# Mixer of a hybrid decoder layer: VectorE weighs x for the chunk state, and late in a slot does the pooling means and dt's bias ahead of evictions of transposed rows

## The edit

xw is written by VectorE in two halves of 768 columns, one after the second mix and one after the third, in place of one GpSimd operation of 1536 columns. Late in the slot the pooling mean goes ahead of the first eviction of transposed rows, and dt's bias ahead of the second. The waits follow.

```diff
@@ state_mm(e, c, jj), TensorE
-            wait(e, ssd_pool, c, "xw")
+            wait(e, ssd_dve, c, "xw", jj)
@@ chan_tok, ScalarE (and the same in chunk_scales and in a late load of rows)
-            wait(e, ssd_pool, 2 * t - 3, "xw")
+            wait(e, ssd_dve, 2 * t - 3, "xw", 1)
@@ VectorE
+        def weigh_x(e, c, jj):
+            if not is_chunk(c):
+                return
+            t, j = c // 2, c % 2
+            n = H // 2
+            wait(e, ssd_dve, t, "w2")
+            wait(e, chan_act, t, "tok", 2 if jj else 1)
+            wait(e, ssd_mm, c - 1, "state", jj)
+            e.tensor_tensor(xw[:, jj * 768:(jj + 1) * 768].rearrange("p (h d) -> p h d", h=n),
+                            x_tok[t % 2][:, j, jj * 768:(jj + 1) * 768].rearrange("p (h d) -> p h d", h=n),
+                            heads(w2[t % 2][:, j * H + jj * n:j * H + (jj + 1) * n], n),
+                            ALU.mult).then_inc(*ssd_dve.did(c, "xw", jj))
@@ VectorE, one slot
                 mix(e, c, 1)
+                weigh_x(e, c, 0)
                 state_step(e, c, 0)
                 gated(e, c, 0)
                 mix(e, c, 2)
+                weigh_x(e, c, 1)
                 y_off(e, c, 2)
...
-                hn_evict(e, c + 4, 0)
                 window_mean(e, c, 1)
                 window_mean(e, c, 3)
-                hn_evict(e, c + 4, 1)
+                hn_evict(e, c + 4, 0)
                 dt_bias_add(e, c)
                 smp_vector(e, c, "dt")
+                hn_evict(e, c + 4, 1)
                 dt_sums(e, c)
@@ GpSimd
-        def weigh_x(e, c):
...
-            e.tensor_tensor(xw[:].rearrange("p (h d) -> p h d", h=H), x_tok[t % 2][:, j, :].rearrange("p (h d) -> p h d", h=H),
-                            heads(w2[t % 2][:, j * H:(j + 1) * H], H), ALU.mult).then_inc(*ssd_pool.did(c, "xw"))
@@ GpSimd, one slot
                 decay_state(e, c)
-                weigh_x(e, c)
                 state_terms(e, c, 1)
```

More of the change, by code:

```diff
@@ L1417, in chunk_scales @@
             wait(e, ssd_act, t, "sm")
-            wait(e, ssd_pool, c - 3, "xw")
+            wait(e, ssd_dve, c - 3, "xw", 1)
             e.tensor_tensor(w2[t % 2][:], sm[t % 2][:, 1, :], dt_tok[t % 2][:], ALU.mult).then_inc(*ssd_dve.did(t, "w2"))
@@ L2079, in _ @@
                     wait(e, ssd_mm, NCH - 3, "ydiag", 5)
-                    wait(e, ssd_pool, NCH - 3, "xw")
+                    wait(e, ssd_dve, NCH - 3, "xw", 1)
                     e.dma_start(out=xrow[NCH + 3], in_=x2s[384:512, :]).then_inc(*xrow_ld[2].did())
```

## The computation

```python
acum = jnp.cumsum(dtc * a, axis=2)
decay = jnp.exp(jnp.where(causal, acum[:, :, :, None] - acum[:, :, None], -jnp.inf))
cb = jnp.einsum('bclgn,bcsgn->bclsg', cc, bc)
mix = cb[..., None] * decay * dtc[:, :, None]
y_diag = jnp.einsum('bclsgr,bcsgrp->bclgrp', mix, xc)
decay_to_end = jnp.exp(acum[:, :, -1:] - acum)
chunk_states = jnp.einsum('bclgn,bclgr,bclgrp->bcgrpn', bc, decay_to_end * dtc, xc)   # x weighed for the state
h = exp(acum[:, :, -1]) * h + chunk_states
...
m_g = win_sum / cnt - v            # pooling means over 2, 4, 8, 16 positions; then m_g @ pool_w[g]
```

## The kernel as it stood

| | before |
|---|---|
| median of 3 runs | 1249.53 us (1246.66 to 1249.89) |
| profiled execution, its own time | 1249.9 us |
| span of its slowest core | 1248.3 us |
| spans of the 8 cores | 1235.4 to 1248.3 us |
| busy in the span: TensorE, VectorE, ScalarE, GpSimd | 88%, 71%, 68%, 36% |
| busy in 400 to 700 us of the span (mixer) | 264.0, 242.2, 227.2, 127.7 of 300 us |

### Its profile

How to read it: one execution, slowest core, us unless ns; L and a number is a source line. 1 busy time by engine, 2 the same in 40 slices (tenths; PEclk the granted TensorE clock), 3 DMA queues, 4 the chain that set the end, 5 groups by cost and what they waited for, 6 DMA issues and landing times. The chain is left out here.

```text
span 1248.3 us, 30271 instructions; the slowest of 8 cores (1235.4 to 1248.3 us)
## 1 busy us (share of the span) xinstructions
PE 1093.1 (88%) x8103; PEld 647.8 (52%) x8103; DVE 888.4 (71%) x1687; ACT 843.3 (68%) x1864; POOL 451.5 (36%) x923
## 2 busy tenths in 40 slices
PE   3278878888998888989897889999999899989996
PEld 2156556666666666666564434444445344545542
DVE  2237778888888888888776439936993699268852
ACT  3178768787787778778786158846884588467731
POOL 4112444455344453554354048502550264013300
PEclk9979989999999999999999899999999999989999
DMA  9671292222212121122169759613002300221012
GB/s 161 122 98 34 45 164 74 73 77 85 76 47 86 53 94 69 53 77 78 52 132 180 147 133 161 110 68 135 1 1 84 119 1 2 85 77 35 2 46 85
DMA packets 55690, 100.66 MB, mean 81 GB/s; under 512 B 8065, under 2 KB 35641, under 8 KB 55412
## 3 DMA queue, kind: packets, MB, share of 16 engines
q0 software_dynamic: 20640, 30.07, 16.6%
q1 hardware_dynamic: 34166, 65.64, 16.1%
q10 hardware_dynamic: 718, 3.02, 0.8%
HBM read 104.09 MB, written 25.76 MB: 104 GB/s over the span
## 5 line engine op out<-in xcount | busy, mean ns | idle before, releaser
L2477 PE MATMUL ps<-hnA,WA 128*128 128x512 bf16 x1408 | 311.8, 382 | 8.4 <-DVE hnA L2242 6.0
L2235 DVE SCALAR_TENSOR_TENSOR A<-R,vecB,A 128x512 f32<-128x512 f32 x352 | 243.8, 748 | 36.3 <-ACT A L2381 29.7
L2477 PEld LDWEIGHTS ps<-hnA,WA 128*128 128x128 bf16 x1408 | 136.8, 98 | 172.6 <-issue 14.6
L1464 DVE SCALAR_TENSOR_TENSOR Acc<-Rst,vecA,Acc 128x256 f32<-128x256 f32 x384 | 172.3, 514 | 53.7 <-ACT Acc L1051 43.2
L2364 POOL COPY halo<-R 128x2 f32<-128x2 f32 x176 | 85.0, 483 | 285.3 <-ACT R L2380 279.2
L490 PE MATMUL ps<-hnA,WA 128*128 128x256 bf16 x1280 | 172.3, 282 | 10.8 <-ACT Acc L1051 9.7
L2290 PE MATMUL ps<-w_dn_sb,actT 128*128 128x512 bf16 x704 | 155.3, 379 | 1.8 <-DVE actT L2226 1.8
L490 PEld LDWEIGHTS ps<-hnA,WA 128*128 128x128 bf16 x1280 | 124.6, 101 | 39.3 <-issue 16.4
L2380 ACT ACTIVATE R<-ps 128x512 f32<-128x512 f32 x176 | 105.2, 598 | 55.6 <-PE ps L2477 42.3
L2381 ACT ACTIVATE A<-ps,vecB 128x512 f32<-128x512 f32 x176 | 136.2, 774 | 0.0
L1820 POOL COPY Rst<-halo 128x3 f32<-128x3 f32 x128 | 30.7, 242 | 275.1 <-DVE Acc L1464 259.6
(11 more groups left out here) (263 smaller groups left out, 1926.6 us busy)
## 6 DMA issues: line engine op xcount, KB each, us to landing
WA<-w_up POOLq DMA_DIRECT2D x10, 1024.0 KB, 19.4
xres<-x_p SPq DMA_DIRECT2D x16, 512.0 KB, 5.0
x2s<-xres SPq DMA_DIRECT2D x16, 512.0 KB, 2.8
WA<-x2s SPq DMA_DIRECT2D x16, 512.0 KB, 4.2
y_p<-WA SPq DMA_DIRECT2D x16, 512.0 KB, 2.7
xin<-x_p SPq DMA_DIRECT2D x14, 512.0 KB, 4.4
Hs<-st_ssm SPq DMA_DIRECT2D x48, 128.0 KB, 2.1
ssm_s<-Hs SPq DMA_DIRECT2D x48, 128.0 KB, 1.7
```

The costliest lines, as they stand in the source:

```text
L1464: e.scalar_tensor_tensor(Acc[n % 6], Rst[n % 4][:, k:k + T1], cw(k, CONV_ORDER[n % 16]), Acc[n % 6], ALU.mult, ALU.add).then_inc(*conv_dve ...
L2235: e.scalar_tensor_tensor(At(half, fc), Rt(half, fc)[:, k:k + T2], fw(k, cc), At(half, fc), ALU.mult, ALU.add).then_inc(*up_dve.did(t, fc, ...
L2477: m = e.matmul(ps[:, 2 * half + fc % 2, :].rearrange("p (a b) -> p a b", a=2), w_up_of(kc, cc), hnA[:, :, kc, :], start=kc == 0, stop=kc == 7)
```

## On the chip

Run time went down by 0.87%.

| | before | after |
|---|---|---|
| median | 1249.71 us (4 runs) | 1239.15 us (4 runs) |
| ratio after / before | | 0.9913, 95% interval 0.9892 to 0.9935 |
| profiled execution, its own time | 1249.9 us | 1237.8 us |
| spans of the 8 cores | 1235.4 to 1248.3 us | 1229.1 to 1236.3 us |

The kernel is 10.6 us faster.

The account below looks back on a forecast made before the run. The prediction took VectorE and TensorE as both nearly full in 16 mixer slots of about 37 us. The weighing counted nothing; the late order's 16 x 0.6 = 9.6 us, two thirds kept, gave 6.5 us: 1243 us, range 1231 to 1257.

Parts of the forecast that it names:

- the term that was counted: Late in each mixer slot: pooling mean and dt's bias come about 0.6 us earlier, 6.5 us kept over 16 slots.
- the one put at nothing: Early in each mixer slot: moving the weighing of x from GpSimd to VectorE was expected to give no gain.
- the standing: Early in a slot VectorE's mix waits behind GpSimd's weighing, 2.39 us against 0.41; the change removes about 2.0 us per slot.
- the draw on VectorE: In each slot two new weighing operations, 1.8 to 2.0 us together, offset about 2.0 us less of VectorE standing still.
- from a draw on VectorE to no gain: Early in a slot: as VectorE's added and removed time match, moving the weighing was expected to bring no gain.
- two thirds of 9.6 us from the late order: Late in 16 slots: 0.6 us earlier each, 9.6 us; the next wait takes some back, 6.5 us kept.
- The way to slower: In 16 slots new operations stand behind GpSimd's decay and state terms: VectorE loses some 1.3 us a slot, 11 us, 1260 us.

## Looking back

### Why the time was as forecast and the reason was not

The change has two halves: the weighing of x goes from GpSimd to VectorE, and late in a slot the pooling mean and dt's bias go ahead of two evictions. The prediction said 1243 us (1231 to 1257), all of the gain from the second half. The kernel took 1239.15 us, ratio 0.9913 (0.9892 to 0.9935), and the gain came from the first: alone it gave ratio 0.9922, and the second alone 0.9992. So the time came out near the forecast by luck: the term that was counted gave nothing measurable, and the one put at nothing gave it all.

**The main cause.** GpSimd's weighing, 2.95 us a slot, read two tiles from SBUF, and VectorE's mix behind it, which reads two as well, stood until it was done: 2.39 us in place of 0.41 for the third mix of an even slot, 2.45 in place of 0.48 for the second of an odd one. TensorE waits for mixes. With the weighing alone moved the kernel took 1240.35 us, ratio 0.9922 (0.9892 to 0.9952), and TensorE's waits for mixes fell from 16.9 to 6.7 us in 130 to 670 us of one core. Not all of that was kept: the wait for the gated y, which now stands behind the first half of the weighing, rose from 0.4 to 5.0 us. From the first to the last state matmul (the slots; mean of the 8 cores) TensorE idled 5.0 us less in all and was busy 5.9 us less; its clock loss, the full-speed TensorE time that the lower clock took away, was 7.6 us against 13.2. So about half of the gain there came by the clock. With GpSimd then made to weigh once more for nothing, TensorE's waits for mixes were 16.9 us again and the kernel took 1256.64 us; with GpSimd writing zeros for the same 2.6 us they were 6.0 us and it took 1234.60 us. Between these two the slots differ by 14.1 us of TensorE's idle time and 7.8 of its busy time (clock loss 13.4 and 8.5). It is the reading beside VectorE's reading that cost, not GpSimd's time. The Trainium skill, "SBUF — State Buffer", section "SBUF: two separate sides", states that GpSimd and VectorE share a port pair as an exclusive lock, held for a whole instruction, and that a VectorE operation with two SBUF inputs meets it only against a GpSimd operation that reads SBUF. By that rule the memset should leave the mix alone, and the trace agrees: 0.41 us under it, 2.06 under the weighing.

**Right: the standing, and the draw on VectorE.** The prediction had the change remove "about 2.0 us of VectorE standing still per slot" and add 1.8 to 2.0 us of weighing. The mixes of a slot took 1.7 us less (mean of 16 slots on 8 cores), and the two new operations took 2.1. VectorE was busy 462.3 us in the slots before and 460.7 after: a draw.

**Wrong: from a draw on VectorE to no gain.** The step was "On VectorE that is a draw ... I expect no gain from this half". TensorE waits for single mixes, not for VectorE's sum. In an even slot the standing lay ahead of the end of the third mix, and of the new work half lies behind it: from the end of the second mix to the end of the third took 4.9 us before (348.19 to 353.10) and 3.4 after (341.74 to 345.15). In an odd slot the second mix stood, and all of the new work lies behind it: from the end of the first mix to the end of the second took 3.0 us before (383.86 to 386.84) and 1.0 after (377.20 to 378.19); the third mix came no earlier there. And new work fits into waits: with x weighed for the first chunk alone the changed kernel gained just 3.2 us more, not clear of noise, though VectorE was then busy 26 us less.

**Wrong: two thirds of 9.6 us from the late order.** The prediction let the pooling mean and dt's bias come 0.6 us earlier in each of 16 slots and kept 6.5 us of it. With the late order alone the kernel took 1246.56 us against 1247.76, ratio 0.9992 (0.9976 to 1.0007). Its own step held: TensorE's waits for the mean and dt's bias fell by 8.2 us on one core. But 7.1 us came back, 3.7 of it at the next slot's first scaled y: VectorE has the same work to do in another order, so it comes no earlier to the next slot (the waits show the first; this reason for it is argued). The prediction had allowed one third for that; it was nearly all. What was left in the slots, 1.0 us less of TensorE's idle time, stands against 2.0 us more of clock loss.

**Not seen: TensorE's clock.** With both halves the wait for the first scaled y is longer (8.6 us in six waits against 5.0 with the weighing alone), and on one core four of the eight falls of the granted clock in the slots come within 3 us behind such a wait. Here is one of them, in stretches of 1 us of that core of the changed kernel (TensorE busy, weight load, VectorE, ScalarE, GpSimd, granted clock, DMA share, GB/s):

```profile
298.00:299.00 1.00, 0.03 (x1) 0.00 (x0) 0.76 (x3) 1.00 (x6) 1.00 (x2) 1.00 0.08 27
299.00:300.00 1.00, 0.51 (x9) 0.40 (x9) 1.00 (x2) 0.67 (x3) 1.00 (x1) 1.00 0.25 73
300.00:301.00 1.00, 0.37 (x9) 0.30 (x6) 1.00 (x2) 0.00 (x0) 0.30 (x1) 0.86 0.92 214
301.00:302.00 1.00, 1.00 (x5) 0.34 (x3) 1.00 (x4) 0.00 (x0) 0.00 (x0) 0.50 1.02 377
302.00:303.00 1.00, 1.00 (x4) 0.44 (x3) 1.00 (x3) 0.00 (x0) 0.07 (x1) 0.50 1.02 418
```

0.50 is the lower level, 1.2 of 2.4 GHz. The same place with the weighing alone:

```profile
296.00:297.00 1.00, 0.44 (x8) 0.26 (x5) 0.76 (x3) 1.00 (x5) 1.00 (x2) 1.00 0.00 1
297.00:298.00 1.00, 0.61 (x9) 0.40 (x9) 1.00 (x2) 1.00 (x5) 1.00 (x1) 1.00 0.50 133
298.00:299.00 1.00, 0.46 (x6) 0.34 (x7) 1.00 (x3) 0.08 (x1) 0.11 (x1) 1.00 0.98 272
299.00:300.00 1.00, 1.00 (x9) 0.64 (x7) 1.00 (x3) 0.00 (x0) 0.00 (x0) 1.00 0.87 295
```

With the weighing alone the slots took 548.7 us and lost 7.6 us to the clock; with the late order added, 553.3 and 13.1. In return, behind the last slot TensorE no longer waits for the pooling mean (0.77 us in the kernel before), and a row of 12 output matmuls that took 5.30 us there at the lower clock took 2.76 on the same core; the stretch from the last state matmul to the ConvFFN was 41.5 us with the weighing alone and 38.1 with both. So 4.6 us worse in the slots and 3.4 better behind them, in one execution each; the timed ratios (0.9922 without it, 0.9913 with it) don't tell the two apart.

**The way to slower did not come.** The prediction's strongest way to a slower kernel had the new operations stand behind GpSimd's decay of the state and its state terms. They took 1.05 us in the mean against 0.95 undisturbed, and where VectorE came first it was the decay that took 1.96 us in place of 1.47.

### What to carry to other kernels

A VectorE operation that takes many times its usual duration and ends when a GpSimd operation ends, as here 2.39 us in place of 0.41, is likely standing, not working: move or shrink the GpSimd operation, even if VectorE then has more to do in sum. Cost such a move by which result comes earlier to the engine that waits, not by the busy sum of the engine that takes the work. An order that shortens one wait is worth only what the next wait leaves of it, so look for the first result that the reordering does not bring forward. Look also for a wait that grows, here that for the gated y, and at TensorE's clock: a shorter wait for one result is not yet shorter idle time.

### What the runs showed of the hardware

GpSimd writing zeros into SBUF for 2.55 us left VectorE's two-operand operations at 0.41 and 0.94 us, where GpSimd multiplying two SBUF tiles for 2.62 us made the same mix take 2.06 us. The kernel with the zeros was even the fastest with all its work done, 0.9889 (0.9873 to 0.9904) against 0.9922 (0.9892 to 0.9952) without them; the intervals overlap, the mean of the 8 cores' spans in the profiled executions differs by just 1.2 us (1229.9 and 1231.1), and why it might be faster was not tried. The clock loss in the slots ranged from 7.6 us (the weighing alone) to 15.6 (x weighed for the first chunk alone) among kernels whose TensorE work there is the same, a spread of 8.0 us where the whole change was worth 10.6.
